# Modulation pieces as pairs of scale and shift, and the first two projection tiles between them

**Trace summary.** One profiled execution on the slowest core, in us unless ns is written; L12 is line 12 of the kernel. 1 busy time (PEld: TensorE's weight loads), 2 busy tenths in 40 slices (PEclk: granted clock), 3 DMA queues, 4 the chain that ended last, 5 costly groups with the idle time before them and its releaser, 6 DMA issues.

```text
span 1855.7 us, 33404 instructions
## 1 busy us (share of the span) xinstructions
PE 1762.4 (95%) x13514; PEld 1669.4 (90%) x13514; DVE 1249.5 (67%) x2063; ACT 858.2 (46%) x1479; POOL 494.5 (27%) x404
## 2 busy tenths in 40 slices
PE   5999998889999999999999999897989999999997
PEld 2899986678999999999999999676889999999997
DVE  2688684567744677766765567655777777788886
ACT  1455337644332131321325643574445566666663
POOL 4000011055343150331551000203543232332235
PEclk9999999999999999999999999999999999999998
DMA  8652230021357869688528762202422677877662
GB/s 346 251 204 81 74 105 17 1 75 64 137 204 217 317 227 303 248 270 277 195 80 217 183 152 76 68 1 75 92 86 85 200 251 241 296 275 248 228 216 86
DMA packets 117157, 314.04 MB, mean 169 GB/s; under 512 B 27268, under 2 KB 53676, under 8 KB 97292
## 3 DMA queue, kind: packets, MB, share of 16 engines
q1 hardware_dynamic: 110860, 276.87, 42.0%
q0 software_dynamic: 4608, 33.56, 9.3%
q10 hardware_dynamic: 1536, 1.48, 0.2%
HBM read 284.70 MB, written 94.18 MB: 204 GB/s over the span
## 4 chain that ended last, share of the span: by engine, by line
PE 83%; DVE 8%; issue 3%; ACT 3%; DMA 2%; SPq 0%; ACTq 0%; POOL 0%; POOLq 0%; DVEq 0%
PE PS L2236 46%; PE PS L2305 18%; PE PS L2510 2%; DMA ADA<-ada 2%; PE PS L2601 2%; PE PS L2538 1%; PE PS L2700 1%; PE PS L2672 1%; PE PS L2559 1%; PE PS L2527 1%; PE PS L2683 1%; PE PS L2614 1%; DVE MPR L1720 1%; PE PS L2373 1%; DMA SS<-s 1%
## 5 line engine op out<-in xcount | busy, mean ns | idle before, releaser
L2236 PE MATMUL PS<-HH,HI 128*128 128x320 f32 (+1 forms) x1280 | 300.3, 316 | 4.7 <-DVE HL L1469 4.7
L2236 PE MATMUL PS<-HL,HI 128*128 128x320 f32 (+1 forms) x1280 | 295.6, 312 | 0.0
L2236 PE MATMUL PS<-HH,LO 128*128 128x320 f32 (+1 forms) x1280 | 294.0, 311 | 0.0
L928 ACT CAST HI<-RAW 128x2048 fp32r<-128x2048 f32 x64 | 121.9, 1904 | 274.5 <-PE PS L2236 247.7
L2236 PEld LDWEIGHTS PS<-HH,HI 128*128 128x128 f32 x1280 | 215.6, 191 | 5.2 <-issue 5.1
L2236 PEld LDWEIGHTS PS<-HL,HI 128*128 128x128 f32 x1280 | 219.6, 192 | 0.0
L2236 PEld LDWEIGHTS PS<-HH,LO 128*128 128x128 f32 x1280 | 217.3, 191 | 0.0
L2305 PE MATMUL PS<-FB,WHL 128*128 128x320 f32 x1344 | 199.3, 310 | 6.2 <-DVE TMP L1597 3.2
L2305 PEld LDWEIGHTS PS<-FB,WHL 128*128 128x128 f32 x1344 | 197.1, 188 | 8.3 <-DVE WHL L1514 6.4
L2305 PE MATMUL PS<-HB,WHL 128*128 128x322 f32 (+1 forms) x1344 | 201.4, 312 | 2.6 <-DVE TMP L1597 1.4
L2305 PEld LDWEIGHTS PS<-HB,WHL 128*128 128x128 f32 x1344 | 200.3, 190 | 3.3 <-issue 3.3
(11 more groups left out here) (343 smaller groups left out, 2894.9 us busy)
## 6 DMA issues: line engine op xcount, KB each, us to landing
RAW<-ws SPq DMA_DIRECT2D x64, 1024.0 KB, 5.1
wp<-ws SPq DMA_DIRECT2D x32, 1024.0 KB, 8.2
RAWB<-wp SPq DMA_DIRECT2D x128, 256.0 KB, 4.2
WM<-adt SPq DMA_DIRECT2D x48, 512.0 KB, 9.1
RAWB<-ws SPq DMA_DIRECT2D x96, 256.0 KB, 3.6
FS<-hb SPq DMA_DIRECT2D x28, 640.0 KB, 9.3
ADA<-ada SPq DMA_DIRECT2D x16, 1024.0 KB, 7.6
wp<-ws POOLq DMA_DIRECT2D x16, 1024.0 KB, 10.4
```

The source lines that it names most:

```text
L928: nc.scalar.copy(HI[g % 2][:, :], RAW[g % 2][:, :]).then_inc(hi_ready, 1)
L2236: last = pe.matmul(bank(2 * u + a)[:, 0:e], w[:, cols], m[:, a * HT:a * HT + e], start=(k == 0 and f), stop=(k == KT - 1 and e_))
```

**Timings so far.**

- time, median of 3 runs: 1861.81 us (1859.56 to 1863.92)
- profiled execution: 1857.48 us, span 1855.7 us
- PE (TensorE matmul) busy: 1762.4 us, 95% of the span
- DVE (VectorE): 1249.5 us, 67%
- ACT (ScalarE): 858.2 us, 46%
- POOL (GpSimd): 494.5 us, 27%
- DMA: 314.04 MB, mean 169 GB/s

**Task.**

```python
mod = jax.nn.silu(c) @ ada_w[l] + ada_b[l]            # c_ctx for the context tokens
sh1, sc1, g1, sh2, sc2, g2 = jnp.split(mod, N_MOD, axis=-1)
h = _rms_norm(x, lp['norm1_g']) * (1 + sc1) + sh1
proj = h @ lp['w_in']
...
x = x + g1 * mix
h2 = _rms_norm(x, lp['norm2_g']) * (1 + sc2) + sh2
x = x + g2 * (jnp.square(jax.nn.relu(h2 @ lp['w_ff1'])) @ lp['w_ff2'])
```

**Change tried.** The eight pieces now come in the order 4, 0, 5, 1, 6, 2, 7, 3, so that every two of them give scale and shift of two k-tiles. They lie in other buffers (PRO). X comes behind the first piece, the first chunk of weights (RAW) behind the third. VectorE and ScalarE fill HH and HL for two k-tiles as soon as their pair of pieces is there (`pair_in`), and TensorE runs the matmuls of these two k-tiles for projection tiles 0 and 1 side by side (`first_tiles`): those of the first pair behind the fifth piece, of the second behind the seventh, the rest behind the loop. In the first layer the sums of squares and the root come ahead of the loop over tiles, on ScalarE ahead of the second chunk's `split_hi`; the split of the first chunk on VectorE stands behind the first pair.

```diff
--- before.py
+++ after.py
@@ -227,8 +227,10 @@
         GCP = place("GCP", [P, 2, LEAF])
         BTP = place("BTP", [P, 2, LEAF])
 
-        ada_at = [r_t + i * 8192 for i in range(3)] + [r_o] + [r_h + i * 8192 for i in range(5)]
+        ada_at = [r_t + i * 8192 for i in range(3)] + [r_o]
         ADA = [place(f"ADA{i}", [P, KT, AC], F32, w) for i, w in enumerate(ada_at)]
+        PRO = [place(f"PRO{i}", [P, KT, AC], F32, w)
+               for i, w in enumerate([r_split + 2 * KT * CH * 4] + [r_z + i * 8192 for i in range(3)] + ada_at[3:4] + ada_at[0:3])]
         MODB = [place(f"MODB{i}", [P, AC], F32, r_o + 8192 + i * 1024) for i in range(2)]
         CB = place("CB", [P, 2, D], F32, r_t)
         WM = [place(f"WM{i}", [P, D], F32, r_t + 8192 + i * 4096) for i in range(3)]
@@ -459,7 +461,7 @@
 
             for k in range(KT):
                 q = 32 * (k % 4)
-                last = pe.matmul(bank(6)[q:q + 32, j % 2 * AC:(j % 2 + 1) * AC], SC[:, k, :], ADA[buf][:, k, :],
+                last = pe.matmul(bank(6)[q:q + 32, j % 2 * AC:(j % 2 + 1) * AC], SC[:, k, :], buf[:, k, :],
                                  start=(k < 4), stop=(k >= 4))
             return last
 
@@ -486,7 +488,15 @@
                                                   in1=vec.unsqueeze(2).broadcast_to([P, KT, 2]),
                                                   op0=ALU.add, op1=ALU.mult)
 
-        pro_buf = [4, 5, 6, 7, 8, 0, 1, 2]
+        PIECE = (4, 0, 5, 1, 6, 2, 7, 3)
+
+        def copied(j):
+
+            return j + 1 + 2 * (max(j - 1, 0) // 2)
+
+        def gained(c):
+
+            return copied(min(2 * c + 2, 7)) + 2
         blocks = [[LB if s == LB else (s if d == 0 else LB - 1 - s) for d in range(2)] for s in range(NB)]
 
         with nc.Block() as block:
@@ -497,13 +507,12 @@
                 sp.dma_start(VA[:, :], t["va"][0]).then_inc(setup, 16)
                 sp.dma_start(FG[:, :], t["fg"]).then_inc(setup, 16)
                 for j in range(8):
-                    if j == 2:
+                    if j == 1:
                         sp.dma_start(K[:, :], t["K"]).then_inc(k_in, 16)
+                        sp.dma_start(X[:, :, :, :], t["xT"]).then_inc(x_in, 16)
                     if j == 3:
-                        sp.dma_start(X[:, :, :, :], t["xT"]).then_inc(x_in, 16)
-                    if j == 6:
                         sp.dma_start(RAW[0][:, :], t["ws"][0]).then_inc(raw_in[0], 16)
-                    sp.dma_start(ADA[pro_buf[j]][:, :, :], t["ada"][0, j]).then_inc(mw_in[j], 16)
+                    sp.dma_start(PRO[j][:, :, :], t["ada"][0, PIECE[j]]).then_inc(mw_in[j], 16)
                 sp.dma_start(RAW[1][:, :], t["ws"][1]).then_inc(raw_in[1], 16)
 
                 def refill(g):
@@ -779,6 +788,8 @@
                     o = base(l)
                     if l:
                         pool.wait_ge(S["w_mm"], o["w_mm"])
+                    else:
+                        pool.wait_ge(pro_mm, 8)
                     for c in (0, C_LAT + LAT, C_CTX + CTX):
                         nc.gpsimd.memset(QKV[:, :, c:c + 1], 0.0).then_inc(S["pads"], 1)
 
@@ -943,6 +954,9 @@
 
                     act.wait_ge(nss, q + 1)
                     nc.scalar.activation(RT[:, 0:NB], bank(4)[:, 0:NB], ACT.Sqrt, bias=eps, scale=1.0 / D).then_inc(nrt, 1)
+
+                def norm_row(q):
+
                     act.wait_ge(nrb, q + 1)
                     nc.scalar.copy(flat(RB[:, :, :]), pair(2)).then_inc(nrd, 1)
 
@@ -1105,10 +1119,14 @@
                 act.wait_ge(k_in, 16)
                 act.wait_ge(setup, 32)
                 act.wait_ge(x_in, 16)
-                act.wait_ge(pro_ev, 10)
-                shift_hi(0)
-                for k in range(KT):
-                    norm_hi(0, k)
+                for c in range(4):
+                    act.wait_ge(pro_ev, gained(c))
+                    ks = slice(2 * c, 2 * c + 2)
+                    part = nc.scalar.copy(HH[:, ks, T:T + 2], MOD[:, ks, :])
+                    if c == 3:
+                        part.then_inc(S["h_sh"], 1)
+                    norm_hi(0, 2 * c)
+                    norm_hi(0, 2 * c + 1)
                 for l in range(DEPTH):
                     o, g0 = base(l), l * CHUNKS
 
@@ -1146,6 +1164,8 @@
                             nc.scalar.activation(SQT[i % 2][:, :], QKV[:, conv_at(i), 1:642], ACT.Square).then_inc(S["csq"], 1)
 
 
+                    if l == 0:
+                        root(0)
                     for j in range(PT_ + 1):
                         if j % 2 == 0 and j // 2 + 1 < PT_ // 2:
                             act.wait_ge(S["w_mm"], o["w_mm"] + j)
@@ -1154,7 +1174,9 @@
                             act.wait_ge(S["par_in"], o["par_in"] + 32)
                             act.wait_ge(S["pads"], o["pads"] + 3)
                         if j == 1:
-                            root(2 * l)
+                            if l:
+                                root(2 * l)
+                            norm_row(2 * l)
                         if j == CKV0 + 1:
                             act.wait_ge(S["css"], o["css"] + 8)
                         if j == Z0 + 1 and l == 0:
@@ -1424,6 +1446,7 @@
                                 split_hi(g0 + t0 // 2 + 1)
                             if c == 0 and e == 1:
                                 root(q)
+                                norm_row(q)
                             if e:
                                 mlp_out(c, e - 1)
                             if l + 1 < DEPTH and c == 0 and e == 4:
@@ -1483,7 +1506,26 @@
 
                     dve.wait_ge(nrt, q + 1)
                     nc.vector.reciprocal(RT[:, 0:NB], RT[:, 0:NB]).then_inc(nrr, 1)
-                    dve.wait_ge(nrd, q + 1)
+
+                def pair_in(c):
+
+                    dve.wait_ge(pro_tr, 2 * c + 2)
+                    ks = slice(2 * c, 2 * c + 2)
+                    mod = MOD[:, 0:2 * KT, :].rearrange("p (s k) g -> p s k g", s=2)[:, :, ks, :]
+                    row = bank(7)[:, 0:4 * KT].rearrange("p (s k g) -> p s k g", s=2, g=2)[:, :, ks, :]
+                    vec = VA[:, 0:2 * KT].rearrange("p (s k) -> p s k", s=2)[:, :, ks]
+                    nc.vector.tensor_tensor(mod, row, vec.unsqueeze(3).broadcast_to([P, 2, 2, 2]), ALU.add).then_inc(pro_ev, 1)
+                    dve.wait_ge(pro_ev, gained(c) - 1)
+                    nc.vector.scalar_tensor_tensor(out=GAIN[:, 0, ks, :], in0=MOD[:, KT + 2 * c:KT + 2 * c + 2, :], scalar=1.0,
+                                                   in1=VA[:, 2 * KT + 2 * c:2 * KT + 2 * c + 2].unsqueeze(2).broadcast_to([P, 2, 2]),
+                                                   op0=ALU.add, op1=ALU.mult).then_inc(pro_ev, 1)
+                    dve.wait_ge(S["h_hi"], 2 * c + 1)
+                    part = nc.vector.tensor_tensor(HL[:, ks, T:T + 2], MOD[:, ks, :], HH[:, ks, T:T + 2].bitcast(F32), ALU.subtract)
+                    if c == 3:
+                        part.then_inc(S["h_sl"], 1)
+                    dve.wait_ge(pro_ev, gained(c))
+                    norm_lo(0, 2 * c)
+                    norm_lo(0, 2 * c + 1)
 
                 def fast_mlp(l, residual):
 
@@ -1692,22 +1734,17 @@
                     nc.vector.tensor_copy(BI[:, n % 4, :], PS[:, 2 * (n % 2) + 1, HT:W1])
                     nc.vector.tensor_tensor(TMP[n % 2][:, :, :], even(n % 2), RB[:, :, :], ALU.mult).then_inc(S["w_ev"], 1)
 
+                dve.wait_ge(setup, 32)
                 for j in range(8):
                     dve.wait_ge(pro_mm, j + 1)
                     if j >= 2:
                         dve.wait_ge(pro_tr, j - 1)
                     nc.vector.tensor_copy(MODB[j % 2][:, :], bank(6)[:, j % 2 * AC:(j % 2 + 1) * AC]).then_inc(pro_ev, 1)
-                    if j == 6:
+                    if j in (2, 4, 6):
+                        pair_in(j // 2 - 1)
+                    if j == 2:
                         split_lo(0)
-                dve.wait_ge(pro_tr, 8)
-                dve.wait_ge(setup, 32)
-                ada_bias(0, 2 * KT, VA[:, 0:2 * KT]).then_inc(pro_ev, 1)
-                dve.wait_ge(pro_ev, 9)
-                ada_gain(0, KT, VA[:, 2 * KT:3 * KT]).then_inc(pro_ev, 1)
-                shift_lo(0)
-                dve.wait_ge(pro_ev, 10)
-                for k in range(KT):
-                    norm_lo(0, k)
+                pair_in(3)
                 def mod_tile(n, j, w, cond):
 
                     if n == 0 or n == MF:
@@ -1763,9 +1800,13 @@
                         link(nc.vector.tensor_tensor(w, w, prod, ALU.add))
 
                     R = [SMALL[:, k, :] for k in range(14)]
+                    if l == 0:
+                        root(0)
                     for j in range(PT_ + 1):
                         if j == 1:
-                            root(2 * l)
+                            if l:
+                                root(2 * l)
+                            dve.wait_ge(nrd, 2 * l + 1)
                         if j >= 1:
```

(27 more changed lines are left out.)

**Effect.** Change in run time: +0.27%.

The changed kernel takes 1864.87 us (median of 19 runs, 1862.04 to 1867.36) against 1859.63 us for the kernel before in as many runs: a ratio of 1.0027, 95% interval 1.002 to 1.0033, so about 5 us slower. The forecast was 1860.5 us, a gain of about 1 us on the 1861.81 us that the kernel before had taken in three runs; what was measured lies in the forecast's range (1855.5 to 1865.5 us), but the change made the kernel slower and not faster.

The account below looks back on a forecast made before the run. DMA was taken to bound the first pieces, then the Silu of CBX behind tile 2: tiles 0 and 1 end 5 to 6 us earlier, but the kernel gains only 1 us, giving 1860.5 us, range 1855.5 to 1865.5 us.

Parts of the forecast that it names:

- The path: Behind tile 2, TensorE waits for the MODB row copy, which follows the Silu of CBX (64.04 us) and the split behind it.
- The step that failed: Load of CBX, waiting for the last pair and second split: issue near 56 us, landing near 63 us, Silu gaining 1 us.
- The fifth of the eight pieces: In the prologue on TensorE: piece five was estimated to start near 32 us.
- The four pieces from there: Prologue from piece five: four pieces of 1.94 us, turns and two packets of 4.6 us reach 47 us, if the clock rises.
- The two packets: Prologue matmuls of tiles 0 and 1 between the pieces: 24 per pair, 4.6 us each, about half of 9.18 us for 48.
- the gain of the side-by-side tiles: Tiles 0 and 1, half of them moved between the pieces, end near 57 us instead of 62.5 us: 5 to 6 us earlier.
- The way to slower that was named: Matmuls between the pieces stay at the low clock, last pair 5 us later, CBX drags the kernel to 1866 us; slower 0.18.

**Why the prediction was wrong.**

**The main cause** of the 5 us is the load of CBX, the conditions for the next modulation rows, and not the matmuls of the new prologue. Its load waits until HL, the low part of the projection's input, is complete and the second chunk of weights is split; it was issued at 60.69 us instead of 53.78 us. With only this load, and what follows it on its queue, made late in the old kernel, that kernel took 1863.7 us, 4 us more; with them issued earlier in the changed kernel, it took 1860.54 us, level with the old one.

**The path was named right.** The prediction said that tiles 0 and 1 would end earlier but that the kernel would follow the Silu of CBX, since ScalarE does it ahead of a split of weights; VectorE copies a row of modulation to MODB behind that split, and TensorE waits for the copy. The trace shows this chain line by line, and the dependence was confirmed by moving the Silu behind the split: the changed kernel then took 1857.87 us.

**The step that failed is the time at which CBX is loaded.** The prediction put it near 56 us and found a gain of 1 us at the Silu; measured were 60.69 us and a loss of 3.7 us. Three terms were too small. The fifth of the eight pieces of modulation weights was to start near 32 us, an estimate given without its terms, and started at 34.81 us: this is the largest miss, 2.8 us. The four pieces from there, with two packets of 24 matmuls of the first tiles, were to take 15 us and took 16.1 us; at the 1.94 us a piece that the prediction named, its sum is already 17.0 us without the turns, so the 15 us rested on a rise of the clock on the way. And from the end of the last pair's products for HL to the load of CBX 4 us were counted and 5.0 us taken (55.67 to 60.69 us): in this stretch ScalarE loads a table and takes the root (1.28 and 0.27 us) before its part of the split (1.80 us), and VectorE's part takes 2.30 us. The two packets were sized well in their sum: 5.31 and 3.67 us against 4.6 us each.

**Why the fifth piece was late.** VectorE works in order, and the fourth row copy, for which the fifth piece waits, stood behind the work on the first pair of pieces (two k-tiles of HL) and the first split of weights. The first pair's products for HL took 5.55 us, the later ones 1.94 us. By the old kernel's trace the first pair's four products would have taken 2.2 us (a quarter of the 8.86 us for all of HL) and the split 3.28 us; they took 5.55 and 2.28 us, together 2.3 us more, which is most of the 2.8 us. GpSimd was squaring X beside the first pair (timelines of VectorE and then of GpSimd in the changed kernel):

```profile
26.58 5.55 DVE L1492 SCALAR_TENSOR_TENSOR HL<-X,GAIN,HH 128x512 fp32r<-128x512 f32 x4
...
47.91 1.94 DVE L1492 SCALAR_TENSOR_TENSOR HL<-X,GAIN,HH 128x512 fp32r<-128x512 f32 x4
```

```profile
30.12 1.86 POOL L731 TENSOR_TENSOR SQA<-SQA,TC 128x640 f32<-128x640 f32 x1
32.06 3.38 POOL L729 TENSOR_TENSOR TC<-X 128x640 f32<-128x640 f32 x1
```

GpSimd lost time as well: beside the products two of its sums took 2.00 and 1.86 us, against 1.54 us alone, and beside the split that followed a squaring took 3.38 us, against 1.25 us alone. That they contend was not tried by a run of its own. Other executions fit it: with VectorE's first split moved behind the fourth row copy, the second pair's products stood beside GpSimd too and took 3.24 us instead of 1.93 us. That the DMA slows the products does not fit: in the old kernel a k-tile's two products took 2.39 us beside GpSimd and 0.92 us on average afterwards, with the DMA engines busy throughout 44 to 48 us (shares of 0.95 and 1.00). The Trainium skill, page "SBUF — State Buffer", section "Who interferes with whom", states that a VectorE instruction with two inputs from SBUF contends with a GpSimd instruction that reads SBUF; the 5.55 against 1.94 us agree with it. The late start is only part of the delay: with the first split moved behind the fourth row copy the fifth piece started 2.3 us earlier, but the last pair only 1.2 us, and the kernel took 1862.36 us.

**A term was missing: TensorE's clock behind the wait.** The prediction let the kernel follow the Silu one for one. The row copy was 3.7 us late, but the piece behind tile 3 was 5.8 us late: TensorE had been idle for 6.87 us, the granted clock stood at 0.50, and a piece, a turn and the first quarter of a tile's matmuls ran at half speed. That cost 2.8 us; the old kernel waited 0.7 us at the end of this stretch, so 2.1 us were left. With the load of CBX issued earlier in the changed kernel the row copy was 0.4 us earlier than in the old kernel and the same piece still 1.9 us later, so the clock cost 2.3 us net there, behind a wait of 2.49 us. The Trainium skill, page "TensorE: Matmul & The Clock Gate", section "Part 1: The HAM clock gate", says that the engine's default is the throttled clock and that activity releases it; the trace agrees, 0.50 during and after the wait and 0.94 again between 82 and 84 us.

**Where the gain of the side-by-side tiles went.** The piece behind tiles 0 and 1 started at 60.81 us instead of 62.60 us, a gain of 1.8 us where 5 to 6 us were forecast for the end of these tiles. It all ran out in the wait behind tile 2. Even where the Silu held nobody up, moved behind the split in both kernels, the changed kernel was not seen to be faster than the old one (1857.87 and 1856.44 us, with intervals that overlap). In the two profiled executions VectorE's products with CBX start as soon as its Silu is done, 0.9 us later in the changed kernel; whether this is what takes the gain in the others is not shown.

**The way to slower that was named** (CBX drags the kernel to 1866 us) is close to what happened, by another cause than the one given: not matmuls that stay at the low clock (the two packets took 9.0 us together, and 9.2 us were counted), but a prologue that started its second half 2.8 us late and took 2 us more from there to the load.

**What to carry to other kernels.**

Before moving work into a gap ahead of the last transfer, list every later load whose buffer or queue waits for the end of that work, and count its slack: here 3 us stood between CBX landing and its use, and the load came 7 us later. When a side chain makes TensorE wait, add to its delay the price of the clock behind the wait, if it falls: in this stage 2 us. And where an engine works in order, put an operation that waits for a late load (the Silu here) behind those on which the busiest engine depends: this one edit took 3 us off the old kernel and 7 us off the changed one.

**What the runs showed of the hardware.**

TensorE's clock fell to 0.50 behind a wait of 2.49 us, and in another kernel behind one of 1.64 us, while in the kernel before a wait of 1.37 us left it at 1.00. These are single executions, and what decides between them stays open. In the changed kernel's prologue the first tiles' matmuls took twice as long at first (two of them every 0.54 us until 41 us, then every 0.29 us) while the clock column read 1.00 throughout. In the old kernel with the Silu moved the column read 0.50 from 20 to 48 us, and 1.00 in the old kernel itself, though a piece took 1.93 us in both. There the durations tell more than the column.
